# Which engine adds an expert's value beside a scan step, and by which position this is decided

## The chip, the cores and the metric

The kernel runs on one core of a Trainium2 chip. The metric is the device time of one execution in microseconds (us), as a median of runs. The engines are TensorE (PE in the views), VectorE (DVE), ScalarE (ACT), GpSimd (POOL) and SyncE (SP); transfers run on 16 DMA engines beside them.

## The reference

Two layers treat one context tile of 128 tokens and four latent tiles of 128 tokens, with the model width 1024. A layer is a mixer and then an expert part. The mixer projects its input, runs three scans in both directions (GLA, mLSTM, SSD) in which every tile takes the state of the tile before it, and projects back. The expert part (PEER) picks for each token 8 x 16 = 128 experts and adds up their rows:

```python
def block(args):
    xb, ib, gb = args
    act = jax.nn.gelu(jnp.einsum('thkd,td->thk', jnp.take(pu, ib, axis=0), xb), approximate=False) * gb
    return jnp.einsum('thk,thkd->td', act, jnp.take(pv, ib, axis=0))
```

What matters here is the last line: for each token a weighted sum of 128 rows of `pv`, 1024 wide. Since the addition may be made in any order, it can be shared by two engines and joined at the end.

## The kernel before

**Tiles and stages.** The work has ten tiles (`it`): tile 0 of each layer is the context tile, 1 to 4 are the latent ones, so 0 to 4 belong to the first layer and 5 to 9 to the second. Stages go by groups: in-projection (`ip`) of a group's tiles, one scan step (`sc`) per tile, then the mixer's end (`mx`) of each tile. A scan step has 16 ticks, k0 to k15, in which all engines have their part. Of them this text needs k0 (the first matmuls of the step, lines 1877 to 1883), k3 and k7 (no special work, only places where expert work may stand), k12 (the matmuls called ssd, lines 1941 and 1947, and att, line 1955), k13 (`at`, VectorE, line 1253) and k14 (TensorE, lines 1967 to 1994). k14 takes its input from `at`, and `at` takes it from att. "Step 3" below is the scan step of tile 3.

**Expert work.** A tile's 128 expert slots are treated as 64 pairs. For each slot GpSimd gathers one row per token from the table, into a ring of eight slots in SBUF; a slot is gathered anew when its value has been added (`slot_done`, which waits for a counter of VectorE, `e_vd`, or of TensorE, `e_v`). For a pair VectorE makes two dot products (line 1466), ACT the gelu (line 1725), VectorE the weights (`weigh`, line 1437), and then the two value rows are added, by one of two ways:

- TensorE (`v_pair`): ACT makes a diagonal matrix of the slot's weights (`diag`, line 1719, four buffers), and TensorE multiplies it with the row in two halves of 512, into two PSUM banks (line 2073; four instructions in the trace for each slot);
- VectorE (`value_sums`): one instruction adds weight times row to an accumulator in SBUF (line 1452; the first one of a tile is line 1449).

At the end of a tile both sums are joined.

**The order.** `ORDER` is a list written by the program: ticks of the mixer and pairs of the expert part, spread between each other by the ticks' weights (`spread_over`, `order_of_work`). Every engine walks it, so it gives each engine's order of instructions. The expert work of tiles 0, 4 and 5 runs beside the in-projection, the scans and the mixer's first tile of the next group ("apart"): tile 0 beside steps 1 to 4, tile 4 beside step 5, tile 5 beside steps 6 to 9. The other tiles run beside mixers, and all their values are added by TensorE. For an "apart" tile the parts of a pair don't stand at one position: dots at the pair's own, gelu one position on, weights two, diagonals three and the value sums four positions on (`VALUE_AT`, a table from position to pairs).

**Who adds.** `summed_by_vector(N)` says for a slot N whether VectorE adds it. It reads the table `BESIDE`, which holds for each position of an "apart" tile the kind of the last tick before it. Before the change it looks up the position of the pair itself, where its dots stand: both slots go to VectorE beside an in-projection, the odd slot only beside a scan, none beside a mixer. The sums stand four positions later, so a pair whose dots stand at the end of an in-projection has its sums at the beginning of a scan.

Of the kernel before, what the change touches and what calls it, by code (L numbers as in the profile page):

```python
# [56 lines left out]
SCAN = tuple(f"k{i}" for i in range(16))  # L57
# [12 lines left out]
def tick_table():  # L70

    ticks = []
    for r, (l, tiles) in enumerate(GROUPS):
        n = len(tiles)
        ticks.append((("ip", r, "go"), 0.1))
        for i in range(n):
            ticks.append((("ip", r, f"x{i}"), 6.0))
        late = []
        beside = {3: ["smt"], 4: ["gb"], 5: ["zz", "cv0"], 6: ["cv1", "cv2"], 7: ["cv3", "cv4"], 8: ["cv5"]}
        for j in range(NBLK):  # L80
            for h in halves(r, j):
                ticks.append((("ip", r, f"b{j}.{h}"), (7.0 if n > 1 else 3.5 if BLOCKS[j] not in FEAT else 1.8) if j else 3.5))
                for e in late:
                    ticks.append((("ip", r, e), 0.3))
                late = [f"e{j}.{h}"]
            for e in beside.get(j + 1, ()):
                ticks.append((("ip", r, e), 2.0))
        for e in late:
            ticks.append((("ip", r, e), 0.3))
        ticks.append((("ip", r, "met"), 0.1))  # L90
        ticks.append((("sc", r, "go"), 3.0))
        for k in range(n):
            for name in SCAN:
                ticks.append((("sc", l * TILES + tiles[k], name), 2.3))
        ticks.append((("sc", r, "met"), 0.1))
        ticks.append((("mx", r, "go"), 1.0))
        for s in tiles:
            for name in MIX:
                w = 2.5 if name in ("can", "oh0", "oh1", "oi0", "oi1", "oj0", "oj1") else 6.0 if name == "ld" else \
                    3.5 if name.startswith("out") else 1.3  # L100
                ticks.append((("mx", l * TILES + s, name), w))
        ticks.append((("mx", r, "met"), 0.1))
    return ticks


TICKS = tick_table()
# [56 lines left out]
def apart(it):  # L163


    return it in (0, 4, 5)


def stands_at(near, far, end):


    table = {}
    for G in range(DEPTH * TILES * PAIRS):
        at = G + near
        if apart(G // PAIRS):
            at = max(at, min(G + far, (G // PAIRS + 1) * PAIRS + end))
        table.setdefault(at, []).append(G)
    return table


GELU_AT, WEIGH_AT, DIAG_AT, VALUE_AT = stands_at(0, 1, -1), stands_at(1, 2, 0), stands_at(1, 3, 0), stands_at(1, 4, 0)


def values_fetched_at():


    table = {}
    for G in range(DEPTH * TILES * PAIRS):
        it, g = divmod(G, PAIRS)
        if apart(it):  # L190
            table.setdefault(G + (g < PAIRS - 4), []).append(G)
        elif it and apart(it - 1) and g < 4:
            table.setdefault(it * PAIRS, []).append(G)
    return table


FETCH_AT = values_fetched_at()


# [13 lines left out]
def work_beside():  # L213


    beside, now = {}, ""
    for ev in ORDER:
        if ev[0] == "m":
            now = TICKS[ev[1]][0][0]
        elif ev[0] == "e" and ev[1] < DEPTH * TILES:  # L220
            beside[ev[1] * PAIRS + ev[2]] = now if ev[1] in (0, 4, 5) else ""
    return beside


BESIDE = work_beside()


def summed_by_vector(N):


    beside = BESIDE[N // 2]
    return beside == "ip" or (beside == "sc" and N % 2 == 1)


ON_DVE = [0]
for _n in range(DEPTH * TILES * SLOTS):
    ON_DVE.append(ON_DVE[-1] + summed_by_vector(_n))
# [99 lines left out]
def build(nc, io):  # L337
# [4 lines left out]
    with ctx:  # L342
# [648 lines left out]
        def _(ve):  # L991
# [447 lines left out]
            def value_sums(G):  # L1439
                it = G // PAIRS  # L1440
                for N in (2 * G, 2 * G + 1):
                    if summed_by_vector(N):
                        n = N % SLOTS
                        v, w = ring[:, n % RING, D:2 * D], AW[:, n % 16:n % 16 + 1]
                        ve.wait_ge(e_aw, G + 1)
                        if halved(N):
                            ve.wait_ge(e_gatv[n % RING], value_loads(N))
                        if by_vector(N) - 1 == by_vector(it * SLOTS - 1):
                            v_.tensor_scalar(ACC, v, w, None, ALU.mult).then_inc(e_vd, 1)
                        else:  # L1450
                            ve.wait_ge(e_vd, by_vector(N) - 1)
                            v_.scalar_tensor_tensor(ACC, v, w, ACC, ALU.mult, ALU.add).then_inc(e_vd, 1)  # L1452
# [66 lines left out]
        def _(ae):  # L1519
# [191 lines left out]
            def diag(G):  # L1711
                ae.wait_ge(e_aw, G + 1)
                for N in (2 * G, 2 * G + 1):
                    if summed_by_vector(N):
                        continue
                    q = by_tensor(N) - 1
                    if q >= DIAGS:
                        ae.wait_ge(e_v, q - DIAGS + 1)
                    a_.activation(DG[:, q % DIAGS * P:(q % DIAGS + 1) * P], ident, ACT.Copy,  # L1719
                                  scale=AW[:, N % 16:N % 16 + 1]).then_inc(e_dg, 1)  # L1720
# [613 lines left out]
```

## Time and profile before

| what | us |
|---|---|
| median of 3 runs | 4667.29 (4654.21 to 4667.35) |
| the profiled execution | 4667.6 |
| its span, first to last instruction | 4665.8 |
| TensorE busy | 3574.5 |
| VectorE busy | 3125.3 |
| GpSimd busy | 2090.5 |
| ACT busy | 1091.3 |

The profile is one execution. Its times are counted from the span's start. A busy time is the sum of an engine's instructions; a wait is the idle time before one, with the instruction that ended it. The granted clock is the TensorE clock as the records show it: 1.00 is 2.4 GHz, 0.50 is 1.2 GHz. Durations in the timeline overlap a little from one instruction to the next, so lengths of stretches are taken from start to start.

### The profile page before, as it was taken

The page shows a single profiled execution, that of the slowest core. Times are in us where ns is not written, and L with a number is a line of the kernel's source. Part 1 is how long each engine was busy: PE and PEld are TensorE (multiplying, and loading weights), DVE is VectorE, ACT ScalarE, POOL GpSimd, SP SyncE. Part 2 cuts the span into 40 slices and gives each one's busy share as a digit, 9 for nine tenths or more (in the row PEclk, how much of TensorE's full clock was granted, in tenths as well). Part 3 has the DMA queues.
Part 4 walks back from the last instruction along what each step waited for, and adds up shares of the span by engine and source line. Part 5 has one row for each costly group of instructions (what it writes and reads, how often), then busy time and mean ns, then how long its engine had stood idle before and what let it go on. Part 6 is the DMA issues. An engine that isn't in the chain of part 4 may idle for free.

```text
span 4665.8 us, 39890 instructions
## 1 busy us (share of the span) xinstructions
PE 3574.5 (77%) x11372; PEld 1858.7 (40%) x11372; DVE 3125.3 (67%) x7065; ACT 1091.3 (23%) x2759; POOL 2090.5 (45%) x1816
## 2 busy tenths in 40 slices
PE   8872978667977977976667598966787787797776
PEld 3431566433423432433433257743343243343222
DVE  1236868676686686686868576867568568668555
ACT  1101234312222222222411223421222222222211
POOL 0102665445444443346756565543444344444433
PEclk9886988888999999998779798877999999999999
DMA  8565976869999999999998987785999999999998
GB/s 308 192 250 203 341 299 207 319 220 387 371 414 420 374 414 416 371 415 396 343 379 319 350 327 262 244 298 185 392 367 412 411 370 407 418 377 412 422 422 353
DMA packets 368478, 1607.93 MB, mean 345 GB/s; under 512 B 48417, under 2 KB 89633, under 8 KB 245377
## 3 DMA queue, kind: packets, MB, share of 16 engines
q0 software_dynamic: 241920, 1342.28, 73.1%
q1 hardware_dynamic: 126240, 262.99, 15.3%
q8 instruction: 91, 1.49, 0.1%
q14 instruction: 131, 1.07, 0.1%
q10 hardware_dynamic: 96, 0.10, 0.0%
HBM read 1568.02 MB, written 37.20 MB: 344 GB/s over the span
## 4 chain that ended last, share of the span: by engine, by line
PE 35%; DVE 26%; DMA 24%; issue 7%; POOL 3%; ACT 2%; SPq 1%; DVEq 0%; ACTq 0%; POOLq 0%
DMA big<-in_experts,big 19%; PE bank L2073 13%; DVE big L1466 8%; PE bank L1821 4%; PE bank L2047 3%; PE bank L1816 3%; PE bank L2018 3%; PE bank L1770 3%; POOL big L2193 2%; DVE big L1452 2%; DVE big L1365 1%; DVE big L1367 1%; DVE big L1364 1%; DMA big<-in_gnorm_w 1%; DMA big<-modd 1%
## 5 line engine op out<-in xcount | busy, mean ns | idle before, releaser
L2073 PE MATMUL bank<-big 128*128 128x512 f32 x4416 | 2155.3, 637 | 623.8 <-ACT big L1719 581.0
L1466 DVE CUSTOM_DVE_ANT_0 big<-big 128x1024 f32<-128x1024 f32 x1280 | 1550.8, 1231 | 545.2 <-DMA big<-in_experts,big 490.4
L2193 POOL DMA_INDIRECT big<-in_experts,big x880 | 1001.5, 1138 | 1352.4 <-PE bank L2073 1229.3
L2073 PEld LDWEIGHTS bank<-big 128*128 128x128 f32 x4416 | 859.0, 202 | 1853.5 <-issue 1076.8
L2199 POOL DMA_INDIRECT big<-in_peer_v,big x400 | 492.3, 1231 | 423.1 <-PE bank L2073 198.8
L2190 POOL DMA_INDIRECT big<-in_peer_u,big x400 | 469.5, 1174 | 428.4 <-DVE big L1424 189.0
L1719 ACT ACTIVATE big<-big 128x128 f32<-128x128 f32 x1104 | 388.9, 395 | 824.4 <-DVE big L1437 713.4
L1725 ACT ACTIVATE big<-big 128x2 f32<-128x2 f32 x640 | 130.2, 204 | 1413.2 <-DVE big L1466 1396.7
L1777 PE MATMUL bank<-big 128*128 128x128 f32 x240 | 47.4, 363 | 251.7 <-DVE big L1029 134.1
L1452 DVE SCALAR_TENSOR_TENSOR big<-big 128x1024 f32<-128x1024 f32 x173 | 222.1, 1284 | 9.0
L1821 PE MATMUL bank<-big 128*128 128x256 f32 x960 | 215.7, 385 | 11.0 <-DVE big L1086 6.0
L1816 PE MATMUL bank<-big 128*128 128x128 f32 (+1 forms) x768 | 217.6, 444 | 2.0 <-DMA big<-in_w_in 2.0
L1437 DVE TENSOR_TENSOR big<-big 128x2 f32<-128x2 f32 x640 | 103.4, 162 | 162.1 <-ACT big L1725 129.2
L1821 PEld LDWEIGHTS bank<-big 128*128 128x128 f32 x960 | 184.1, 193 | 41.6 <-issue 9.4
L1770 PE MATMUL bank<-big 128*2 128x512 f32 x384 | 174.1, 608 | 16.6 <-DMA big<-in_b_ada 9.3
L2047 PEld LDWEIGHTS bank<-big 128*128 128x128 f32 x1280 | 158.3, 200 | 23.0 <-issue 17.3
L2047 PE MATMUL bank<-big 128*128 128x128 f32 x1280 | 159.4, 284 | 3.7 <-DVE big L1379 3.7
L1816 PEld LDWEIGHTS bank<-big 128*128 128x128 f32 x768 | 119.8, 197 | 99.0 <-issue 96.8
L2018 PE MATMUL bank<-big 128*128 128x512 f32 x320 | 150.9, 619 | 3.9 <-DVE big L1326 3.9
L1777 PEld LDWEIGHTS bank<-big 128*128 128x128 f32 x240 | 39.2, 189 | 272.1 <-DVE big L1029 102.3
L1725 ACT ACT_TABLE_LOAD x109 | 139.8, 1283 | 13.1 <-SPq L404 10.6
L1008 DVE TENSOR_TENSOR big<-bank,big 2x512 f32<-2x512 f32 x24 | 16.3, 680 | 184.6 <-PE bank L1770 179.2
(245 smaller groups left out, 3165.6 us busy)
## 6 DMA issues: line engine op xcount, KB each, us to landing
big<-in_w_ada SPq DMA_DIRECT2D x24, 2048.0 KB
big<-in_w_in SPq DMA_DIRECT2D x48, 1024.0 KB, 9.4
big<-modd SPq DMA_DIRECT2D x34, 512.0 KB, 21.7
big<-in_w_out SPq DMA_DIRECT2D x16, 1024.0 KB, 17.6
big<-in_peer_wq SPq DMA_DIRECT2D x16, 1024.0 KB, 25.6
big<-in_experts,big POOLq DMA_INDIRECT x880, 10.8
y_d<-big SPq DMA_DIRECT2D x20, 512.0 KB, 6.9
big<-y_d SPq DMA_DIRECT2D x20, 512.0 KB, 11.3
```

The lines of the kernel that those rows point to most:

```text
L1452: v_.scalar_tensor_tensor(ACC, v, w, ACC, ALU.mult, ALU.add).then_inc(e_vd, 1)
L1466: v_.tensor_tensor_reduce(ring[:, j, 0:D], ring[:, j, 0:D], EU[it % 2], 1.0, 0.0, ALU.mult, ALU.add, DOT[:, n % 16:n % 16 + 1]).then_inc(e ...
L1719: a_.activation(DG[:, q % DIAGS * P:(q % DIAGS + 1) * P], ident, ACT.Copy, scale=AW[:, N % 16:N % 16 + 1]).then_inc(e_dg, 1)
L1770: i = mm(ps[4 + u % 2][0:2, :], CS2[:, 2 * k:2 * k + 2], WA[u % 3][:, 512 * k:512 * k + 512], start=(k == 0), stop=(k == KC - 1))
L1816: i = mm(out[:, 0:n * P], w[:, k, h * P:(h + 1) * P], UT[:, k, 0:n * P], start=(k == 0), stop=(k == KC - 1))
L1821: i = mm(out[:, 256 * (q % 2):256 * (q % 2) + 256], UT[:, k, q * P:(q + 1) * P], w[:, k, :], start=(k == 0), stop=(k == KC - 1))
L2018: i = mm(ps[2 + h][:, :], YT[:, k * P:(k + 1) * P], wo[k // 2][:, k % 2, 512 * h:512 * h + 512], start=(k == 0), stop=(k == KC - 1))
L2047: i = mm(ps[2 + h // 4][:, h % 4 * P:(h % 4 + 1) * P], wq[h // 2][:, k, h % 2 * P:(h % 2 + 1) * P], U2T[:, k * P:(k + 1) * P], start=(k == ...
L2073: i = mm(ps[4 + h][:, :], DG[:, q % DIAGS * P:(q % DIAGS + 1) * P], ring[:, n % RING, D + 512 * h:D + 512 * h + 512], start=first, stop=last)
L2190: g_.indirect_dma_start(ring[:, n % RING, 0:D], None, io["peer_u"], offset(N)).then_inc(e_gat[n % RING], 16)
L2193: g_.indirect_dma_start(ring[:, n % RING, :], None, io["experts"], offset(N)).then_inc(e_gat[n % RING], 16)
L2199: g_.indirect_dma_start(ring[:, j, D:2 * D], None, io["peer_v"], offset(N)).then_inc(e_gatv[j], 16)
```

## The change

A table `ADDED_AT` gives for a pair the position where its values are added, and `summed_by_vector` now looks up the label of that position. Within a scan the label depends on the tick: after k8 to k14 it is "sc late", else "sc". Beside an in-projection and beside "sc late" VectorE adds both slots of a pair; beside any other scan tick, and beside a mixer, TensorE adds both. Nothing else is edited; all that follows from `summed_by_vector` (the counters, the diagonals, the waits of the gathers) follows it.

```diff
--- before.py
+++ after.py
@@ -181,6 +181,9 @@
 GELU_AT, WEIGH_AT, DIAG_AT, VALUE_AT = stands_at(0, 1, -1), stands_at(1, 2, 0), stands_at(1, 3, 0), stands_at(1, 4, 0)
 
 
+ADDED_AT = {G: at for at, some in VALUE_AT.items() for G in some}
+
+
 def values_fetched_at():
 
 
@@ -217,6 +220,9 @@
     for ev in ORDER:
         if ev[0] == "m":
             now = TICKS[ev[1]][0][0]
+            if now == "sc":
+                name = TICKS[ev[1]][0][2]
+                now = "sc late" if name in SCAN[8:15] else "sc"
         elif ev[0] == "e" and ev[1] < DEPTH * TILES:
             beside[ev[1] * PAIRS + ev[2]] = now if ev[1] in (0, 4, 5) else ""
     return beside
@@ -228,8 +234,7 @@
 def summed_by_vector(N):
 
 
-    beside = BESIDE[N // 2]
-    return beside == "ip" or (beside == "sc" and N % 2 == 1)
+    return BESIDE.get(ADDED_AT[N // 2]) in ("ip", "sc late")
 
 
 ON_DVE = [0]
```

By the order of the work, pairs with sums in the scan steps stand as follows (slots added by VectorE at each position, before and after; the rest of a pair's two slots is TensorE's):

| step | positions, first part | positions from k8 to k14 | k15 |
|---|---|---|---|
| 1 | k1, k4: 2 to 0 | k8, k12: 2, unchanged | 1 to 0 |
| 2 | k3, k7: 1 to 0 | k10, k14: 1 to 2 | |
| 3 | k1, k5: 1 to 0 | k9, k12: 1 to 2 | |
| 4 | k0, k3, k7: 1 to 0 | k11, k14: 1 to 2 | |
| 5 | start, k1, k3, k5: 2 to 0; k7: 1 to 0 | k9, k11, k13: 1 to 2 | |
| 6 | k2, k6: 2 to 0 | k10, k14: 2, unchanged | |
| 7 | k2, k6: 1 to 0 | k10, k14: 1 to 2 | |
| 8, 9 | k2, k6 (9: k3, k7): 1 to 0 | k11: 1 to 2 | 1 to 0 |

Beside the mixer's start of tiles 1, 5 and 6 (the first to follow the steps) four pairs each go from 1 to 0. At the start of the second layer's two in-projections, of the context tile (beside expert tile 4) and of the latent tiles (beside expert tile 5), four pairs each go from 0 to 2.

## Rows read from the trace of the kernel before

**Rows 1.** Busy shares and chain by engine from the page; clock from the view of cores

```profile
PE 3574.5 (77%) x11372; PEld 1858.7 (40%) x11372; DVE 3125.3 (67%) x7065; ACT 1091.3 (23%) x2759; POOL 2090.5 (45%) x1816
...
PE 35%; DVE 26%; DMA 24%; issue 7%; POOL 3%; ACT 2%; SPq 1%; DVEq 0%; ACTq 0%; POOLq 0%
...
core 0: 4665.8 us, clock 0.898
```

**Rows 2.** Costliest groups of the page: group | busy us, mean ns | idle before

```profile
L2073 PE MATMUL bank<-big 128*128 128x512 f32 x4416 | 2155.3, 637 | 623.8 <-ACT big L1719 581.0
...
L1452 DVE SCALAR_TENSOR_TENSOR big<-big 128x1024 f32<-128x1024 f32 x173 | 222.1, 1284 | 9.0
```

**Rows 3.** TensorE in k14, steps 1, 2, 5, 6: window, length, busy, clock, DMA, GB/s

```profile
699.52:716.22 16.70, 16.70 (x92) 0.50 0.63 219
763.14:772.27 9.13, 9.13 (x94) 1.00 0.91 301
...
2338.31:2354.71 16.40, 16.40 (x92) 0.52 0.95 335
2915.43:2931.80 16.37, 16.37 (x92) 0.51 0.82 291
```

**Rows 4.** Timeline, TensorE before k14 in steps 8, 6, 1: start, length, what [wait]

```profile
3015.59 1.88 PE L2073 MATMUL bank<-big 128*128 128x512 f32 x4
...
3021.42 0.65 PE L1967 MATMUL bank<-big 128*64 128x256 f32 x4 [0.43 <-DVE big L1253]
...
2910.50 3.68 PE L1955 MATMUL bank<-big 128*128 128x64 f32 x32
2915.43 0.79 PE L1967 MATMUL bank<-big 128*64 128x256 f32 x4 [1.25 <-DVE big L1253]
...
699.52 1.12 PE L1967 MATMUL bank<-big 128*64 128x256 f32 x4 [3.57 <-DVE big L1253]
```

**Rows 5.** Timeline, VectorE at pairs of steps 8, 6 and 4

```profile
3017.19 1.28 DVE L1452 SCALAR_TENSOR_TENSOR big<-big 128x1024 f32<-128x1024 f32 x1
3018.39 1.22 DVE L1466 CUSTOM_DVE_ANT_0 big<-big 128x1024 f32<-128x1024 f32 x1
...
2915.96 2.70 DVE L1452 SCALAR_TENSOR_TENSOR big<-big 128x1024 f32<-128x1024 f32 x2
...
828.18 2.07 DVE L1466 CUSTOM_DVE_ANT_0 big<-big 128x1024 f32<-128x1024 f32 x1
```

**Rows 6.** Timeline, TensorE from ssd to att in steps 2, 3, 4

```profile
747.43 2.87 PE L1941 MATMUL bank<-big 128*128 128x64 f32 x16 [3.96 <-DVE big L1232]
...
757.02 2.67 PE L2073 MATMUL bank<-big 128*128 128x512 f32 x4
759.53 0.67 PE L1955 MATMUL bank<-big 128*128 128x64 f32 x5
...
803.97 1.89 PE L1941 MATMUL bank<-big 128*128 128x64 f32 x16
...
809.27 3.68 PE L1955 MATMUL bank<-big 128*128 128x64 f32 x32
...
856.14 2.39 PE L1941 MATMUL bank<-big 128*128 128x64 f32 x16 [3.55 <-DVE big L1232]
...
863.20 1.88 PE L2073 MATMUL bank<-big 128*128 128x512 f32 x4
```

**Rows 7.** Windows, TensorE in k0 of steps 2 and 7

```profile
718.70:724.48 5.78, 5.78 (x53) 1.00 0.53 208
...
2931.80:2942.57 10.77, 10.77 (x53) 0.50 0.98 349
```

**Rows 8.** Timeline, VectorE in step 1 and TensorE at the start of step 5

```profile
657.80 1.85 DVE L1186 TENSOR_TENSOR_SCAN big<-big 4x128 f32<-4x128 f32 x1 [1.02 <-DMA big<-in_state]
...
2281.79 0.80 PE L1877 MATMUL bank<-big 128*128 128x128 f32 x2 [12.47 <-DMA big<-la_d]
```

**Rows 9.** Chain of waits in the mixer of tile 0: start, length, what

```profile
924.10 1.72 PE bank L2073 x4
```

## Prediction

> **What bounds the kernel now.** I read first the page's busy shares and the chain of work that ended last, then the costliest groups, then the scan stages alone. TensorE is busy 77% of the span and VectorE 67%, and the chain is shared by TensorE 35%, VectorE 26% and DMA 24% [rows 1]: no engine bounds the whole, each stage has its own limit. The change acts in the nine scan steps with expert work beside them. Step 1 runs beside expert tile 0, step 5 beside tile 4, steps 2 to 4 beside tile 0, steps 6 to 9 beside tile 5; most last some 50 us. The timelines show who leads in a step: TensorE from k14 over the boundary through k0 (its matmuls stand with no wait between them), VectorE from k3 to k13, where TensorE shows waits on VectorE's lines. Only eight gathered slots are ahead, so what a scan step loses or wins moves all that follows it; I find nothing later that would absorb it.
>
> One view decides. In the stretches table k14 takes 9.13 us at a granted clock of 1.00 (2.4 GHz) in step 2, and the same in 3, 4, 7, 8 and 9 (six rows, of which one stands). In steps 1, 5 and 6 the same 92 matmuls take 16.4 to 16.7 us at 0.50 to 0.52 (1.2 GHz) [rows 3]. What precedes them differs. In step 8 a value product (1.88 us) stands between the ssd and att matmuls, and TensorE then waits 0.43 us for VectorE before k14. In step 6 no product stands there, since its late pairs already have both sums on VectorE; TensorE waits 1.25 us and comes back at half clock. Step 1, with no late product either, waits 3.57 us [rows 4]. The change gives the second half of seven other steps the very shape of steps 1 and 6. Step 5 lost the clock although products preceded it, so a product is no guarantee.
>
> **The prices.** A slot's product is four instructions of line 2073, 1.88 us at full clock [rows 4] and up to 2.67 us when the clock is down [rows 6]; over all, 4416 of 0.637 us. A VectorE sum is one instruction of line 1452, 1.28 us (173 of them besides the three first of a tile) [rows 2]; two take 2.70 us, and a dot 1.22 us [rows 5]. So a pair's position takes VectorE 2.4 us without sums, 3.7 us with one, 5.0 us with two. Counting the hand-written order by ticks, VectorE's sums go from 176 to 160 (tile 0: 72 to 62, tile 4: 40 to 38, tile 5: 64 to 60) and the products from 1104 to 1120. Spread evenly this would be 16 x 1.88 = 30 us more of TensorE and 20 us less of VectorE; where they lie matters more.
>
> **Part by part, against the profiled run (4667.6 us, span 4665.8; the median of the three runs, 4667.29, is the same).**
>
> 1. k14 in steps 2, 3, 4, 7, 8, 9. The product before att goes, and VectorE, which makes k14's input after its pair, has one sum more. In step 4 att would end 3.68 us after ssd; VectorE would need about 1.4 (ys) + 5.0 (pair) + 0.7 us (at). So the wait before k14 grows from 0.43 to some 3.5 us; in steps 2 and 7 the pair stands earlier, and the same addition gives 1.6 to 3.5. No row of before shows these six after the edit. The bounds are the rows of k14 at either level: 9.13 us (clock held) and 16.37 us (lost). I take the second, since steps 1 and 6, nearest in shape, both lost it: 6 x 7.24 = +43.4 us.
>
> 2. k0 after them. After step 6 the next k0 runs 10.77 us at 0.50; after step 1, where k15's product stands between, 5.78 us at 1.00 [rows 7]. Steps 2 and 9 have a pair's products in front as step 1 to 2 has; steps 3, 4 and 8 don't: 3 x 4.99 = +15.0 us (bounds 0 and 25).
>
> 3. Products at the boundary, where TensorE leads. Gone are one each at k14's end in steps 2 and 7 (-1.8 each); added is one each at k15 of steps 1 and 8, at k1 of step 3 and at k0 of step 4 (+1.9 each): +4.0 us. The diagonals on ACT for them wait only for products two pairs back, long done, and hide under ACT's 23%; uncovered they would cost 0.4 us each.
>
> 4. k3 to k13 in steps 2, 3, 4, 7, 8, 9. In step 2 TensorE waited 3.96 us for VectorE before ssd, then ran ssd at half clock: 9.59 us from the first ssd matmul to the product, 2.51 us for the product. In step 3, where a product filled that wait, ssd took 5.30 us to the start of att; step 4 lies between, 7.06 us [rows 6]. After the edit k7's pair has two products, which fill the wait, so I take 5.30 us in all. VectorE also has one sum less at k3 or k7 (-1.3 where VectorE leads, which it doesn't from k0 to k2) and one more after ssd (+1.3). Walked through the rows: step 2 -5.4, steps 4 and 9 -1.7 each, step 3 +1.3, step 8 +0.3, step 7 0: -7.2 us (bounds -14 and +5).
>
> 5. Steps 1, 5 and 6, whose k14 is already slow. Early pairs lose two VectorE sums each (2.70 us), and their products run in TensorE's waits. In step 1 a DMA of the state ends a wait of VectorE right behind the first such pair, so that pair's gain is hidden [rows 8]; step 6 has the same: -2 and -1.5. In step 5 nine early sums go, one stands under the 12.47 us wait for a DMA [rows 8], and three late ones come; net -6 x 1.28 = -7.7 at most, I take half: -4. Together -7.5 us (bounds -11 and -2).
>
> 6. In-projection and mixer, through the shift of four positions. Six products of the mixers come onto TensorE where the chain passes through line 2073 already (1.72 us each) [rows 9] and others leave VectorE where it leads: tile 0 +2.4, tile 4 -0.5, tile 5 -2.0. In the in-projections some eight slots in each of two stages move to VectorE: 0 in tile 4 (VectorE has idle time there, the chain is in DMA), -0.5 in tile 5 (+4.6 VectorE, -3.4 and about -1.7 of products): -0.6 us (bounds -4 and +5).
>
> Waits: the gathers on POOL wait for the slot's sum. VectorE's counter takes the place of TensorE's there; queued behind are later gathers, then the dots. The sum now ends with the second of the pair, about 1.4 us later than the product could; the DMA share beside the scans leaves room for it, so 0, at worst 13 x 1.4 = 18 us.
>
> Sum: 43.4 + 15.0 + 4.0 - 7.2 - 7.5 - 0.6 = +47.1, so 4667.6 + 47.1 = 4715 us.
>
> **A rule against this.** The mean granted clock of the run is 0.898 [rows 1]; at two levels, 1.0 and 0.5, that is 20% of the recorded time at the lower one. The Trainium skill, "TensorE: Matmul & The Clock Gate", section "What's actually happening", says that for modelling the ramp costs under 1% of a typical span. By that the whole clock cost would be under 46.7 us and the sum at most 4667.6 + 46.7 - 11.3 = 4703 us. The trace differs already: 7.24 us for one stretch and several such stretches per layer, because the clock is lost again and again.
>
> **Rivals.**
>
> *The clock holds in k14.* Then steps 3 to 6 alone count: 4.0 - 7.2 - 7.5 - 0.6 = -11.3, that is 4656 us, faster than before. For it: the products that the first half gains keep TensorE busier between k3 and k8, and in step 3, where a product stands in the wait ahead of ssd, ssd runs at its short time [rows 6]. Against it: steps 1, 5 and 6. It decides at the first matmul of k14: the two terms of the clock, 58.4 us, outweigh the rest if more than about one step in five loses it. 18%.
>
> *It falls in about half of the six.* 1 and 2 halve to +29, the rest stays: +18, 4686 us. For it: what preceded the waits differs from step to step, and step 5 shows that the clock depends on more than the product. 18%.
>
> *VectorE and GpSimd collide in the second half.* A dot took 2.07 instead of 1.22 us [rows 5] once, while GpSimd worked beside it. 13 more late sums x 0.85 = +11, on top of the forecast 4726 us. The Trainium skill, "SBUF — State Buffer", section "SBUF: two separate sides", names a pair of ports that VectorE and GpSimd lock against each other for whole instructions. By that each late sum could wait for a GpSimd operation. The product on TensorE did not. 9%.
>
> **How the numbers follow.** The forecast (five or six of the k14s fall, 55%) is 4715 us, its own range 4695 to 4730. The range 4655 to 4730 takes in the other cases. Outside remain the lower half of the first rival and the upper end of the last. 0.3% is 14 us, about what a measurement here can tell from no change: faster is below 4653, slower above 4681. Of the first rival's 18% some 8 lie below 4653 and 10 within; of the second some 7 within and 11 above; the other two lie above but for 1. Faster 0.09, same 0.18, slower 0.73.
>
> **What would show it.** The stretches of k14 in steps 2 to 4 and 7 to 9 with a clock near 0.50 and 16.4 us; k0 of steps 3, 4 and 8 near 10.8 us; the wait before line 1967 at 1.6 to 3.5 us; ssd of steps 2, 4 and 9 at 5.3 us; 157 instructions of line 1452 and 4480 of line 2073. Wrong would be the mechanism if k14 stays at 9.13 us with these waits, and wrong the balance if the k3 to k13 stretches win more than 14 us, or the eight slots are waited for in the scans.

## The result and the profile after

The changed kernel takes 4679.44 us in the median of 11 runs (4671.47 to 4692.91), the kernel before 4660.24 us in 11 runs. The ratio is 1.0036 with an interval from 1.0026 to 1.0045: slower by 12 to 21 us, 19 by the medians. I had forecast slower, by 47 us. The sign is right and so is the mechanism (TensorE loses its clock in front of k14), but three terms of the sum are not; they are named below.

The page of the changed kernel first, the shares, the chain and the two groups that the change moves; then its mean clock from the view of cores. Line numbers are higher by five than before; in the kernels of the experiments they shift again by a few.

```profile
PE 3621.9 (77%) x11436; PEld 1886.1 (40%) x11436; DVE 3098.4 (66%) x7049; ACT 1096.5 (23%) x2775; POOL 2099.4 (45%) x1816
...
PE 35%; DMA 25%; DVE 24%; issue 7%; ACT 3%; POOL 3%; SPq 2%; PEld 0%; PEldq 0%; DVEq 0%; ACTq 0%; POOLq 0%
...
L2078 PE MATMUL bank<-big 128*128 128x512 f32 x4480 | 2194.2, 639 | 619.0 <-ACT big L1724 579.9
...
L1457 DVE SCALAR_TENSOR_TENSOR big<-big 128x1024 f32<-128x1024 f32 x157 | 202.4, 1289 | 16.3 <-DMA big<-in_peer_v,big 3.2
...
core 0: 4678.2 us, clock 0.893
```

The counts are those of the order: 157 sums on line 1457, 4480 instructions of products. A sum takes 1289 ns on the mean, 1284 before [rows 2]: no collision with GpSimd to be seen there. VectorE's busy time fell by 27 us, TensorE's rose by 47 us; neither says where the end moved.

The stretches of k14, with the columns of [rows 3], in steps 1, 2, 3, 4, 7, 8 and 9:

```profile
695.76:712.49 16.73, 16.73 (x93) 0.50 0.65 209
754.34:763.48 9.14, 9.14 (x92) 1.00 0.96 357
809.18:825.88 16.70, 16.70 (x93) 0.50 0.54 185
876.78:892.69 15.91, 15.89 (x92) 0.54 0.82 276
...
2975.89:2985.02 9.13, 9.13 (x93) 1.00 1.01 382
3025.42:3042.15 16.73, 16.73 (x93) 0.50 0.64 222
3086.48:3103.21 16.73, 16.73 (x93) 0.50 0.39 138
```

Four of the six fell to the lower clock: 3, 4, 8 and 9. Steps 2 and 7 kept the upper one. The timeline of TensorE shows what stands in front, for steps 3, 8, 2 and 7 in that order (the answers to [rows 4]):

```profile
809.18 1.12 PE L1972 MATMUL bank<-big 128*64 128x256 f32 x4 [8.28 <-DVE big L1258]
...
3018.16 3.68 PE L1960 MATMUL bank<-big 128*128 128x64 f32 x32
3025.42 1.12 PE L1972 MATMUL bank<-big 128*64 128x256 f32 x4 [3.58 <-DVE big L1258]
...
754.34 0.65 PE L1972 MATMUL bank<-big 128*64 128x256 f32 x4 [0.63 <-DVE big L1258]
...
2972.26 3.68 PE L1960 MATMUL bank<-big 128*128 128x64 f32 x32
2975.89 0.65 PE L1972 MATMUL bank<-big 128*64 128x256 f32 x4
```

In step 8 no product stands between ssd and att any more, and the wait is 3.58 us, as worked out (3.5). In step 3 it is 8.28 us, as there two pairs, with two sums each, follow one another on VectorE. In step 2 it is 0.63 us and in step 7 there is none.

Per scan step, from the start of its k0 to the next one's (steps 4, 5 and 9: to the end of k14), in the two profiled executions, beside what the forecast's five parts give for it:

| step | before | after | difference | forecast |
|---|---|---|---|---|
| 1 | 74.9 | 73.2 | -1.7 | -0.1 |
| 2 | 55.3 | 46.7 | -8.7 | 0.0 |
| 3 | 50.3 | 62.4 | +12.1 | +15.4 |
| 4 | 53.9 | 66.8 | +12.9 | +12.4 |
| 5 | 72.9 | 73.9 | +0.9 | -4.0 |
| 6 | 64.0 | 59.8 | -4.2 | -1.5 |
| 7 | 51.6 | 49.4 | -2.2 | +5.4 |
| 8 | 48.9 | 62.0 | +13.1 | +14.4 |
| 9 | 51.3 | 56.1 | +4.8 | +5.5 |
| sum | | | +27.0 | +47.5 |
| the rest of the span | | | -14.6 | -0.6 |

The four steps that lost the clock came out at +42.9 where +47.7 was forecast. Steps 2 and 7 make 16.3 of the 20.5 us that the steps differ by. Then the rest of the span, which the forecast took for nothing, won some 15 us in this pair of profiles. (By the medians the whole is 19 us longer, which would leave 8 us.)

### The profile page after: what moved, and what is told of

Its sections match the earlier page's. It is cut to its first block, busy times and chain, and to the rows that moved or that the text cites. A ratio compares the mean times of both kernels' runs of the same rounds, so it can differ in the third digit from the quotient of the medians.

```text
span 4678.2 us, 40020 instructions
## 1 busy us (share of the span) xinstructions
PE 3621.9 (77%) x11436; PEld 1886.1 (40%) x11436; DVE 3098.4 (66%) x7049; ACT 1096.5 (23%) x2775; POOL 2099.4 (45%) x1816
## 4 chain that ended last, share of the span: by engine, by line
PE 35%; DMA 25%; DVE 24%; issue 7%; ACT 3%; POOL 3%; SPq 2%; PEld 0%; PEldq 0%; DVEq 0%; ACTq 0%; POOLq 0%
DMA big<-in_experts,big 19%; PE bank L2078 14%; DVE big L1471 8%; PE bank L1826 4%; PE bank L2052 3%; PE bank L1775 3%; PE bank L1821 3%; PE bank L2023 2%; POOL big L2198 2%; DVE big L1457 1%; DVE big L1370 1%; DVE big L1372 1%; DMA big<-modd 1%; DVE big L1369 1%; ACT big L1724 1%
## 5 line engine op out<-in xcount | busy, mean ns | idle before, releaser
L2078 PE MATMUL bank<-big 128*128 128x512 f32 x4480 | 2194.2, 639 | 619.0 <-ACT big L1724 579.9
L2078 PEld LDWEIGHTS bank<-big 128*128 128x128 f32 x4480 | 877.9, 204 | 1878.0 <-issue 1109.3
L2198 POOL DMA_INDIRECT big<-in_experts,big x880 | 1012.9, 1151 | 1336.8 <-PE bank L2078 1205.6
L2204 POOL DMA_INDIRECT big<-in_peer_v,big x400 | 507.5, 1269 | 418.3 <-PE bank L2078 187.8
L2195 POOL DMA_INDIRECT big<-in_peer_u,big x400 | 458.4, 1146 | 437.4 <-DVE big L1429 190.0
L1782 PE MATMUL bank<-big 128*128 128x128 f32 x240 | 47.7, 365 | 244.2 <-DVE big L1034 157.7
L1457 DVE SCALAR_TENSOR_TENSOR big<-big 128x1024 f32<-128x1024 f32 x157 | 202.4, 1289 | 16.3 <-DMA big<-in_peer_v,big 3.2
L1826 PEld LDWEIGHTS bank<-big 128*128 128x128 f32 x960 | 183.9, 193 | 42.4 <-DMA big<-in_w_in 12.4
L2052 PEld LDWEIGHTS bank<-big 128*128 128x128 f32 x1280 | 157.8, 200 | 23.0 <-issue 17.2
L1821 PEld LDWEIGHTS bank<-big 128*128 128x128 f32 x768 | 120.3, 198 | 99.1 <-issue 95.4
L2023 PE MATMUL bank<-big 128*128 128x512 f32 x320 | 149.1, 613 | 2.7 <-DVE big L1331 2.7
L1782 PEld LDWEIGHTS bank<-big 128*128 128x128 f32 x240 | 39.5, 190 | 263.3 <-DVE big L1034 118.2
L1013 DVE TENSOR_TENSOR big<-bank,big 2x512 f32<-2x512 f32 x24 | 16.3, 680 | 182.6 <-PE bank L1775 177.1
```

Of the source, the lines that this page charges most:

```text
L1821: i = mm(out[:, 0:n * P], w[:, k, h * P:(h + 1) * P], UT[:, k, 0:n * P], start=(k == 0), stop=(k == KC - 1))
L1826: i = mm(out[:, 256 * (q % 2):256 * (q % 2) + 256], UT[:, k, q * P:(q + 1) * P], w[:, k, :], start=(k == 0), stop=(k == KC - 1))
L2052: i = mm(ps[2 + h // 4][:, h % 4 * P:(h % 4 + 1) * P], wq[h // 2][:, k, h % 2 * P:(h % 2 + 1) * P], U2T[:, k * P:(k + 1) * P], start=(k == ...
L2078: i = mm(ps[4 + h][:, :], DG[:, q % DIAGS * P:(q % DIAGS + 1) * P], ring[:, n % RING, D + 512 * h:D + 512 * h + 512], start=first, stop=last)
L2195: g_.indirect_dma_start(ring[:, n % RING, 0:D], None, io["peer_u"], offset(N)).then_inc(e_gat[n % RING], 16)
L2198: g_.indirect_dma_start(ring[:, n % RING, :], None, io["experts"], offset(N)).then_inc(e_gat[n % RING], 16)
```

## The experiments

The change has three edits in one line: where the label is read (the shift), what the first half does, what the late half does. e1, e2 and e3 are the shift alone and with either half. Then idle matmuls test the clock alone. The first three diffs take out the same line of the changed kernel; `...` marks lines left out, and the conditions stand as they were run, with `and False` and `and True`. The medians come from several chips, and the ratios are to the kernel before on the same chip; where the difference of two medians and that of two ratios lie far apart, both are given.

**e1_shift: the shift alone.**

```diff
-    return BESIDE.get(ADDED_AT[N // 2]) in ("ip", "sc late")
+    beside = BESIDE.get(ADDED_AT[N // 2])
+    odd = N % 2 == 1
+    return beside == "ip" or (beside == "sc" and odd) or (beside == "sc late" and odd)
```

> The label is read at the position where values are added, but beside every scan tick it stays as before, odd slot on VectorE (beside an in-projection both, beside a mixer none): the shift alone. Clock theory (the cost of the change is k14 at half clock in steps 3, 4, 8 and 9, which follows from the late half): k14 stays at 9.13 us in six steps, time within 8 us of before, about 4658. If the shift carries the cost (products on the mixer's chain, sums in the in-projections): 10 to 20 us slower than before, 4675.

Measured: 4633.12 us beside 4656.98 for the kernel before on the same chip, ratio 0.9952 (0.9935 to 0.9968): 24 us faster, which neither theory had said. I had overlooked that in steps 1 and 6, where both slots of the late pairs went to VectorE, the shift leaves it the odd slot alone, and so gives TensorE a product. Their k14 went to 9.13 us (from 16.70 and 16.37), and steps 1 and 6 are shorter by 17.3 and 8.7 us. So this result speaks for the clock, but through another door than planned; e8 was made to separate it from the sums.

**e2_early: the shift and the first half.**

```diff
...
+    return beside == "ip" or (beside == "sc" and False) or (beside == "sc late" and odd)
```

> As e1_shift, and beside the scan's first half (k0 to k7, k15) both slots of a pair on TensorE; the late half keeps its one product per pair. Clock theory: the products fill TensorE's waits, ssd runs at full clock, k14 keeps its clock in six steps, and what the change won in its first half stays: 10 to 15 us faster than before, about 4648. Rival (products cost their own length where TensorE leads): 16 more products of 1.9 us, up to 20 us slower than e1_shift.

Measured: 4619.79 us, ratio 0.9925 (0.9908 to 0.9941). That is 13 us below e1, a gain of the size that the clock theory had, though not made as it says. One k14 was lost that I hadn't expected, that of step 3 (16.63 us): ssd begins earlier there, and after the product TensorE waits 2.49 us where it had waited 0.53. In the profiled executions step 3 is longer than in e1 by 8.0 us and step 5 shorter by 11.6 us: k14 of step 5 was lost in e1 and kept here (9.29 us). On balance the early products cost nothing.

**e3_late: the shift and the late half.**

```diff
...
+    return beside == "ip" or (beside == "sc" and odd) or (beside == "sc late" and True)
```

> As e1_shift, and beside k8 to k14 both slots on VectorE; the first half keeps the odd slot there. Clock theory: k14 is lost at least in steps 3, 4, 8 and 9 (4 x 7.6 = 30 us, some of it given back in the mixer), 20 to 35 us slower than before, 4685. Rival (the late sums cost their own length on VectorE, the clock is incidental): 13 x 1.28 = 17 us slower, 4677, and the same whether k14 is slow or not.

Measured: 4702.58 us, ratio 1.0102 (1.0085 to 1.0119): 46 us slower than before and 69 us slower than e1, more than either theory had. All steps but step 2 lost their k14, step 7 too. The late half alone is what makes the change dear; by length on VectorE, its 17 pairs with one sum more make 17 x 1.28 = 22 us of these 69.

**e4_fill: the changed kernel, waits filled.** TensorE multiplies by a block of zeros, so nothing is added to the sums. The lines that make this block are left out below; each of these matmuls is two instructions in the trace.

```diff
+FILL = {1: 14, 3: 32, 4: 12, 5: 36, 6: 6, 8: 14, 9: 14}
...
                     yield TICK["sc", it, "k14"]
+                    for u in range(FILL.get(it, 0)):
+                        mm(ps[4][:, u % 4 * P:u % 4 * P + P], ident, ZERO, start=False, stop=False)
```

> The changed kernel with idle matmuls: between att and k14 TensorE multiplies the identity with a block of zeros into an open bank of the value sums (adds nothing), 6 to 36 matmuls of 128x128 by step, about as long as the wait that stood there (none in steps 2 and 7). Clock theory: with the wait filled k14 runs at 1.00 in 9.2 us in steps 3, 4, 8 and 9 and also in 1, 5 and 6: 7 x 7.6 = 53 us less than the changed kernel at most, some 4630 to 4645. Rival (VectorE's sums, not the clock, set the time): the same as the changed kernel, 4679, since nothing else is edited; if the idle matmuls are only longer than the waits, slower than it.

Measured: 4630.33 us, ratio 0.9954 (0.9928 to 0.998): 49 us less than the changed kernel by the medians, 38 us by the two ratios, with not one sum moved. TensorE's timeline in step 8 of it, and the stretches of k14 in steps 3 and 8:

```profile
2988.24 3.68 PE L1963 MATMUL bank<-big 128*128 128x64 f32 x32
2991.76 3.34 PE L1968 MATMUL bank<-big 128*128 128x128 f32 x28
2995.51 0.65 PE L1977 MATMUL bank<-big 128*64 128x256 f32 x4 [0.40 <-DVE big L1261]
```

```profile
813.30:822.43 9.13, 9.13 (x93) 1.00 0.81 278
2995.53:3004.66 9.13, 9.13 (x93) 1.00 0.95 333
```

k14 begins 39.7 us into step 8, in the changed kernel 40.2 us: VectorE is no faster, only the clock has stayed. This shows the cause: from the same start, k14 takes 9.13 us instead of 16.73. All seven filled steps kept the clock. Step 2, not filled since it hadn't lost it, now did (15.34 us after a wait of about 1.7 us).

**e5_fill4: only step 4 filled.** `FILL = {4: 12}` on the changed kernel.

> The changed kernel with idle matmuls (identity by zeros, 12 of 128x128) before k14 of step 4 alone. Step 4 is the last before the first layer's latent mixer, whose start waits for a load of the norm weights: that load took 15.93 us before and 7.99 us after, and from the end of step 4 to VectorE's first work of the mixer it is 24.5 us before and 13.9 us after. If a slow step 4 is partly given back there: k14 of step 4 shrinks by 7.6 us, the gap grows to some 20 us, and the whole gains only 0 to 4 us on the changed kernel. Rival (no give-back, the gap belongs to the shift of the sums into the mixer): the gap stays at 14 us and the whole gains 7 to 12 us.

Measured: 4672.29 us, ratio 1.0021 (1.0003 to 1.0038), against 1.0036 for the changed kernel: 7 us less, with intervals that overlap. k14 of step 4 took 9.29 us and step 4 as a whole 55.9 instead of 66.8 us. The gap from its end to the mixer's first work grew from 13.9 to 18.1 us, so 4 of the 11 us were given back there, neither all nor none. The load itself stayed where it was in the changed kernel (7.99 us):

```profile
892.19 7.59 DMA big<-in_gnorm_w
```

So it isn't the slow k14 that shortens the load. The time is at the lower edge of the rival's range, and its spread (4658.54 to 4690.94) doesn't tell the two theories apart; the gap does, in part.

**e6_fill89: only steps 8 and 9 filled.** `FILL = {8: 14, 9: 14}`.

> The changed kernel with 14 idle matmuls before k14 of steps 8 and 9 alone. Clock theory: 2 x 7.6 us of k14 and the products at the end of both at full clock (2 x 2 x 0.75): some 18 us less than the changed kernel, 4661, if the second layer gives nothing back; the gap behind step 9 was 23.3 us before and 22.4 us after. Rival (given back there as after step 4): 5 to 10 us less.

Measured: 4659.35 us, ratio 1.0003 (0.9986 to 1.002): 15 to 20 us less than the changed kernel, as without any give-back. Steps 8 and 9 are shorter by 7.8 and 7.3 us. In the profiled execution step 2, whose code is that of the changed kernel, lost its clock.

**e7_early_fill3: e2 with the one lost step filled.** `FILL = {3: 10}` on e2_early.

> e2_early (both slots on TensorE in the first half, odd slot on VectorE in the late half, labels at the place of the addition) with 10 idle matmuls before k14 of step 3, the only step of it that lost the clock there. Clock theory: k14 of step 3 back to 9.3 us and k0 of step 4 from 11.0 to 6 us: 12 us less than e2_early, 4608. Beside e4_fill (the changed kernel with all its waits filled, 4630) it also prices the late sums on VectorE without the clock: 13 to 17 sums of 1.28 us would make some 20 us between the two. Rival (the clock of one step is incidental): as e2_early, 4620.

Measured: 4607.89 us, ratio 0.9877 (0.9858 to 0.9895), where 4608 was forecast: 54 us faster than before and the fastest here. (Part of this closeness is luck: below e2 it lies by 12 us in the medians, but by 22 us in the ratios.) No k14 is lost. The row of the fill and the first matmul of k14 behind it:

```profile
795.76 2.39 PE L1970 MATMUL bank<-big 128*128 128x128 f32 x20
798.39 0.65 PE L1979 MATMUL bank<-big 128*64 128x256 f32 x4 [0.24 <-DVE big L1263]
```

Beside e4 it bounds what the late sums cost without the clock: 22 us between the two medians (36 us by the ratios) for 17 sums, of which step 2's lost clock in e4 takes a part.

**e8_before_fill: the kernel before, filled.** `FILL = {1: 14, 5: 10, 6: 6}` on it.

> The kernel before, with 14, 10 and 6 idle matmuls before k14 of steps 1, 5 and 6, the three steps in which it lost the clock; no sum moves. Clock theory: 3 x 7.3 us of k14 and 5 us of k0 after step 6, some 25 us less than before, 4633, about what e1_shift won (24 us) through its product before k14 in steps 1 and 6. Rival (what e1_shift won is VectorE's 10 fewer sums in steps 1, 5 and 6, not the clock): no gain from the idle matmuls, 4657.

Measured: 4644.91 us, ratio 0.9954 (0.9938 to 0.9971): 17 to 21 us faster than before with no sum moved; all nine k14 ran at the upper clock. The same two steps that e1 had shortened by 26 us, 1 and 6, are shorter here by 16 us, so most of what e1 won there is the clock of k14. The rest of e1's gain in step 1, which took 9.9 us less than in e8, goes with the sums that left it (four by the order) and with ssd at the upper clock (5.4 instead of 10.4 us).

**e9_late27: e7 with both late slots on VectorE in steps 2 and 7.** The label of the late half says "both" for these two steps.

```diff
+                now = ("sc both" if TICKS[ev[1]][0][1] in (2, 7) else "sc late") if name in SCAN[8:15] else "sc"
...
+    return beside in ("ip", "sc both") or (beside == "sc" and False) or (beside == "sc late" and odd)
```

> e7_early_fill3 (4608) with both late slots on VectorE in steps 2 and 7 alone, the two steps in which the changed kernel kept its clock although I had forecast that it would lose it. If the clock alone makes a late sum dear: k14 stays at 9.3 us in both, the product before att and the one at k14's end go, VectorE gains four sums in idle time; within 6 us of e7_early_fill3 and rather below it, 4600 to 4612. If the forecast's first step was right in itself and the changed kernel was lucky there: both lose the clock, 2 x 7.6 us and one or two k0 of 5 us, 4625 to 4635. If each late sum costs its own length: 4 x 1.28 us more, 4613.

Measured: 4626.47 us (4611.03 to 4630.05 in four runs), ratio 0.9922 (0.9892 to 0.9952). It lies in the range of the second case, that both steps lose the clock, but in the profiled execution (4623.72 us) only step 2 lost it, step 7 didn't. Step 2's k14 and the k0 behind it are longer there by 12.3 us. k14's stretches of steps 2 and 7, then the waits ahead of them:

```profile
743.26:759.74 16.48, 16.48 (x92) 0.51 0.72 250
2942.40:2951.50 9.10, 8.99 (x91) 1.00 0.99 376
```

```profile
743.26 0.90 PE L1979 MATMUL bank<-big 128*64 128x256 f32 x4 [0.88 <-DVE big L1263]
...
2942.51 0.65 PE L1979 MATMUL bank<-big 128*64 128x256 f32 x4 [1.25 <-DVE big L1263]
```

A wait of 0.88 us lost the clock in step 2 and one of 1.25 us kept it in step 7. So the wait's length alone doesn't decide at this size, and step 2 stands on the edge: in the changed kernel it held, in e4, e6 and e9 it fell. One of the four runs took 4611 us, near e7; that it is one in which step 2 held would fit, but that run was not profiled.

**e10_late3489: e2 with both late slots on VectorE in steps 3, 4, 8 and 9.** As e9, on e2_early, with `(3, 4, 8, 9)`.

> e2_early (4620, where step 3 alone loses its clock) with both late slots on VectorE in steps 3, 4, 8 and 9 alone, the four in which the changed kernel lost its clock. Clock theory: three more k14 at half clock (4, 8, 9; 3 x 7.6), the products behind them at half (steps 8 and 9, 3 us) and about 8 us for six more sums on the path, less some 5 us given back after step 4: 25 to 35 us more than e2_early, 4645 to 4655. Rival (each late sum costs its own length, wherever it stands): 6 x 1.28 = 8 us more, 4628.

Measured: 4644.36 us, ratio 0.9968 (0.9953 to 0.9984): 25 us more than e2 by the medians (20 by the ratios), at or below the lower end of the clock theory and far above the rival's 8 us. All four k14 are lost (16.5 to 16.7 us), three more than in e2. The gap after step 4 is 14.7 us where e2 has 20.8, and the load in it took 8.76 us where e2 has 14.50.

All kernels by their medians, with the steps whose k14 was lost in the one profiled execution of each:

| kernel | lost | median us | ratio to before |
|---|---|---|---|
| e7 | none | 4607.9 | 0.9877 |
| e2 | 3 | 4619.8 | 0.9925 |
| e9 | 2 | 4626.5 | 0.9922 |
| e4 | 2 | 4630.3 | 0.9954 |
| e1 | 5 | 4633.1 | 0.9952 |
| e10 | 3, 4, 8, 9 | 4644.4 | 0.9968 |
| e8 | none | 4644.9 | 0.9954 |
| e6 | 1 to 6 | 4659.4 | 1.0003 |
| before | 1, 5, 6 | 4660.2 | 1 |
| e5 | 1, 3, 5, 6, 8, 9 | 4672.3 | 1.0021 |
| after | 1, 3 to 6, 8, 9 | 4679.4 | 1.0036 |
| e3 | all but 2 | 4702.6 | 1.0102 |

Between e2 and e7, before and e8, after and e4, only idle matmuls differ.

## Why the prediction was right or wrong

Three steps of the sum failed: k14 (+43 for some +30 us), k0 behind it (+15 for +5) and what follows step 4, taken at nothing, where some 8 to 15 us came back. The parts in turn:

**Part 1, k14: right mechanism, wrong count.** It says "in steps 2 and 7 the pair stands earlier, and the same addition gives 1.6 to 3.5". That is the step that failed first: the waits were 0.63 us and none. I had added the new sum to VectorE's time as though VectorE led throughout. In step 2 it didn't: before the change it stood idle behind att, twice, in this row and the next one.

```profile
761.46 0.69 DVE L1253 TENSOR_TENSOR big<-bank,big 128x512 f32<-128x512 f32 x1 [2.77 <-PE bank L1955]
763.25 0.69 DVE L1253 TENSOR_TENSOR big<-bank,big 128x512 f32<-128x512 f32 x1 [1.09 <-PE bank L1955]
```

In step 7 it had no such idle time. What both steps have in common shows after the change, in the two sums of the late pair in steps 2, 7 and 8:

```profile
744.85 2.70 DVE L1457 SCALAR_TENSOR_TENSOR big<-big 128x1024 f32<-128x1024 f32 x2
...
2966.05 2.84 DVE L1457 SCALAR_TENSOR_TENSOR big<-big 128x1024 f32<-128x1024 f32 x2
...
3019.77 2.71 DVE L1457 SCALAR_TENSOR_TENSOR big<-big 128x1024 f32<-128x1024 f32 x2
```

In step 8 (the pair at k11) they begin 1.6 us after att has begun (3018.16), so the whole pair is on the way to k14. In steps 2 and 7 (the pair at k10) they begin 5.2 and 6.2 us before att (750.03 and 2972.26) and run beside ssd. There the products that the first half gained stand ahead of ssd and hold TensorE up: in step 7 ssd began 2.3 us before the late sum before the change, and begins 0.9 us after the late sums now (2966.96). So the longer pair was covered, but for 0.63 us in step 2. With 4 x 7.6 = +30 instead of six k14 (+43.4) the part would have been 13 us nearer. In the other four the length (15.9 to 16.7 us) is as forecast, and the waits (2.81, 3.58, 3.57 us) are too, but for the 8.28 us of step 3. The rival "in about half of the six" at 4686 us was nearest, partly by luck, since it had nothing of what came back behind step 4; e9 and e3 show that steps 2 and 7 can fall too, so four is what this kernel's small waits gave, not a rule.

**Part 2, k0: one of three.** The stretches of k0 in steps 3, 4, 8 and 9:

```profile
763.48:769.78 6.30, 5.78 (x52) 1.00 1.03 322
825.88:836.65 10.77, 10.77 (x54) 0.50 1.00 349
...
2985.26:2991.90 6.64, 6.11 (x53) 1.00 1.06 316
3047.28:3053.06 5.78, 5.78 (x54) 1.00 0.08 30
```

Step 4 paid the 5 us; steps 3 and 8 didn't, since the k14 ahead of them had held. This term hung on part 1 and fell with it: +5 instead of +15. That k0 has the upper clock behind a k15 product (step 9) was right, but that product ran at the lower one: the two products behind step 8 took 5.3 us where I had 1.9 for each.

**Part 3, products at the boundary:** by the timelines about +5 for +4.0, since those behind steps 1, 8 and 9 run at the lower clock. **Part 4, k3 to k13:** step 2 won more than its -5.4. ssd there, to be read beside [rows 6], starts right after the matmuls ahead of it:

```profile
742.94 1.95 PE L1934 MATMUL bank<-big 128*128 128x128 f32 x16
744.73 1.90 PE L1946 MATMUL bank<-big 128*128 128x64 f32 x16
...
859.95 2.81 PE L1946 MATMUL bank<-big 128*128 128x64 f32 x16 [1.78 <-DVE big L1237]
867.67 2.02 PE L1952 MATMUL bank<-big 128*128 128x256 f32 x4
869.48 4.49 PE L1960 MATMUL bank<-big 128*128 128x64 f32 x32
```

From ssd to att it is 5.30 us in step 2 (744.73 to 750.03), as I took it, and k0 to k14 shrank by 6.9 us. In step 4 ssd was still slow, 9.5 us (859.95 to 869.48), against my 5.30: a wait of 1.78 us in front, and the lower clock. So the two errors have opposite signs. **Part 5:** steps 1, 5 and 6 came out at -5.0, where parts 3 and 5 gave -5.6 for them. That is luck in the sum: step 5 had -4 and came out at +0.9 (the wait before its k14 grew from 2.34 to 9.18 us), step 6 had -1.5 and came out at -4.2.

**Part 6 and "I find nothing later that would absorb it":** wrong. Behind step 4 the mixer's start waits for loads of SyncE's queue. In this chain of waits the last of them took 15.93 us before and 7.99 us after; the row behind is GpSimd's first gather after step 4 in the changed kernel.

```profile
886.78 15.93 DMA big<-in_gnorm_w
```

```profile
898.49 7.99 DMA big<-in_gnorm_w
```

```profile
900.94 0.94 POOL L2204 DMA_INDIRECT big<-in_peer_v,big  x1 [15.32 <-PE bank L2078]
```

Before, the gathers of the next pairs started at 880.91 and ran beside this load, with the DMA engines at a share of 1.01 from 886.8 to 902.7. After, they waited 15.32 us for TensorE's late products, and no gather was issued in the first 2.45 us of the load. From the end of step 4 to the mixer's first work it is 24.5 us before and 13.9 us after, so 10.6 of the 14.4 us by which step 4 ended later are back.

The profiled executions of the experiments split this. The load took 13.6 to 16.4 us in the six kernels in which step 4 keeps a late product (before, e1, e2, e7, e8, e9) and 7.6 to 8.8 us in the six in which both late slots of step 4 go to VectorE (after, e3, e4, e5, e6, e10), whether step 4's k14 held its clock there (e4, e5) or not. So the shorter load comes with the late half, the same edit that costs the clock (e10 against e2, which differ in nothing else, 8.76 for 14.50 us); the shift alone leaves it (15.34 us in e1). The slow k14 takes some 4 to 5 us more: among those six the gap is 18.1 and 19.2 us where the clock held and 13.9 to 14.7 us where it was lost. The rest of the span outside the nine steps splits in the same way, 4139 to 4151 us in the first six and 4125 to 4133 us in the second; the 4 to 5 us of the gap can't be seen in it (4131 us in e4, 4125 us in e5). That the load is shorter because the gathers stand still is argued from the rows, not shown.

**The rivals.** Held everywhere: fell, but it is the case of e7, where the late half keeps one product. The collision of VectorE and GpSimd: fell, the sum is at 1289 ns. That the sums' own length is the cost (tested as rival in e3, e4, e8 and e10): it can't explain the 38 to 49 us between e4 and the changed kernel, which have the same sums. It is a smaller cost beside the clock: e4, with all waits filled, is still 22 us above e7.

**The rule on the clock.** The mean granted clock went from 0.898 [rows 1] to 0.893, and filling the waits in front of k14 alone took 38 to 49 us, 0.8 to 1.0% of the span, off the changed kernel. The Trainium skill, "TensorE: Matmul & The Clock Gate", section "What's actually happening", calls the ramp under 1% of a typical span for modelling. The measurement decides: here one kind of stretch alone comes to about that figure. The 4679 us lie below the 4703 us that the prediction worked out from the rule, but not for its reason: a lost k14 cost what was forecast (7.6 us for 7.24), it was lost less often. Its section "HAM oscillation — how this bites in real kernels" tells of bursts of matmuls with waits between, each coming back at the low clock; the four k14s are that case (15.9 to 16.7 us at a clock of 0.50 to 0.54), with VectorE's line 1258 in the place of a DMA.

## What to carry to other kernels

Work that moves off TensorE can cost more there than it saves, if it stood in a wait: ask of each product what clock the matmuls behind it will find, and price the stretch behind at both levels. When one engine gets an instruction more, look whether it leads at that place, or runs beside work of the engine that waits for it, before adding the length to the path. And where an edit of one line changes several rules at once, split it: here the half of the change that was good (13 us) and the shift (24 us) lay under a half that cost more than both.

## What the runs showed of the hardware

Matmuls with zeros as one operand came with a granted clock of 1.00 in every stretch of k14 that they were put ahead of, 14 in the profiled executions of e4, e5, e6, e7 and e8. A wait as short as 0.88 us (e9, step 2) came with the lower clock for the next 16.5 us, while one of 1.25 us (e9, step 7) didn't; the same 1.25 us in step 6 did, before [rows 4] and after the change. The same code kept the clock in step 2 in one kernel (0.63 us of wait, the changed kernel) and lost it in others (1.73 us in e6), so single steps at this edge go either way. That their 7.6 us, and 5 us of the k0 behind, are part of the spread of the runs is likely but not shown: one execution of each kernel was profiled.
